# Rounding the later weights ahead from DRAM to DRAM, loading h first, and five and three PSUM banks in place of four and four

**Trace summary.** One profiled execution on the slowest core, in us unless ns is written; L12 is line 12 of the kernel. 1 busy time (PEld: TensorE's weight loads), 2 busy tenths in 40 slices (PEclk: granted clock), 3 DMA queues, 4 the chain that ended last, 5 costly groups with the idle time before them and its releaser, 6 DMA issues.

```text
span 3779.1 us, 85168 instructions; the slowest of 8 cores (3739.7 to 3779.1 us)
## 1 busy us (share of the span) xinstructions
PE 3035.4 (80%) x30256; PEld 1611.8 (43%) x30256; DVE 1821.8 (48%) x3277; ACT 1975.9 (52%) x3989; POOL 769.6 (20%) x1192
## 2 busy tenths in 40 slices
PE   4777978886887678888888898897789978898937
PEld 2334534443444334444444454454345435444413
DVE  2235636553654255446436554653565564456422
ACT  2345537543664356456546654754565665566423
POOL 3221223023202220222013204022202120301031
PEclk9989999998999889999998999999899989999968
DMA  9988888589746777766577648556877666754343
GB/s 157 158 180 171 186 215 227 127 174 212 203 134 168 204 194 167 175 210 197 152 201 196 170 145 236 157 157 202 190 159 194 209 185 159 219 185 142 121 141 128
DMA packets 250523, 671.63 MB, mean 178 GB/s; under 512 B 31360, under 2 KB 62592, under 8 KB 250112
## 3 DMA queue, kind: packets, MB, share of 16 engines
q0 software_dynamic: 88560, 255.19, 34.4%
q1 hardware_dynamic: 161552, 411.01, 33.6%
HBM read 683.71 MB, written 136.12 MB: 217 GB/s over the span
## 4 chain that ended last, share of the span: by engine, by line
PE 47%; DMA 22%; issue 11%; ACT 10%; DVE 6%; POOL 4%; ACTq 0%; SPq 0%; DVEq 0%; POOLq 0%
PE bank L543 12%; PE bank L524 9%; PE bank L529 8%; PE bank L553 7%; DMA f_wi<-ffn_win 5%; DMA h_s<-hp_t 4%; POOL hp_t L1376 3%; DMA f_wi<-win_s 2%; PE bank L749 2%; PE bank L494 2%; DMA f_wo<-ffn_wout 2%; DMA hp_t<-h_s 2%; DMA f_wo<-wout_s 2%; DMA m_w<-mix_s 1%; ACT f_sgb L782 1%
## 5 line engine op out<-in xcount | busy, mean ns | idle before, releaser
L524 PE MATMUL bank<-f_xn,f_wi 128*128 128x416 bf16 x3520 | 756.2, 361 | 261.1 <-DMA f_wi<-ffn_win 149.9
L543 PE MATMUL bank<-f_hidb,f_wo 128*128 128x416 bf16 x3520 | 697.4, 352 | 85.2 <-DMA f_wo<-wout_s 46.0
L529 PE MATMUL bank<-f_xn,f_wi 128*128 128x416 bf16 x3520 | 747.9, 359 | 11.8 <-DVE f_hidb L1082 7.4
L524 PEld LDWEIGHTS bank<-f_xn,f_wi 128*128 128x128 bf16 x3520 | 339.8, 102 | 578.9 <-issue 360.1
L1077 DVE TENSOR_TENSOR f_sgb<-f_sgb,bank 128x416 f32<-128x416 f32 x440 | 256.0, 582 | 543.9 <-ACT f_sgb L784 542.2
L543 PEld LDWEIGHTS bank<-f_hidb,f_wo 128*128 128x128 bf16 x3520 | 343.0, 101 | 380.0 <-issue 140.4
L529 PEld LDWEIGHTS bank<-f_xn,f_wi 128*128 128x128 bf16 x3520 | 347.3, 103 | 313.9 <-issue 88.3
L780 ACT ACTIVATE f_sgb<-bank 128x416 f32<-128x416 f32 x440 | 224.7, 511 | 322.6 <-PE bank L524 304.1
L553 PE MATMUL bank<-m_u,m_w 128*128 128x417 bf16 (+3 forms) x1840 | 366.2, 346 | 22.4 <-DVE m_u L1055 10.4
L1082 DVE TENSOR_TENSOR f_hidb<-f_sgb,bank 128x416 bf16<-128x416 f32 x440 | 256.7, 583 | 65.9 <-DVE f_sgb L1077 42.3
L782 ACT ACTIVATE f_sgb<-f_sgb 128x416 f32<-128x416 f32 x440 | 241.9, 550 | 42.3 <-ACT f_sgb L780 2.6
(11 more groups left out here) (199 smaller groups left out, 4154.1 us busy)
## 6 DMA issues: line engine op xcount, KB each, us to landing
f_wi<-win_s SPq DMA_DIRECT2D x286, 512.0 KB, 4.8
f_wi<-ffn_win POOLq DMA_DIRECT2D x154, 512.0 KB, 7.7
f_wo<-wout_s SPq DMA_DIRECT2D x208, 352.0 KB, 3.7
m_w<-mix_s SPq DMA_DIRECT2D x187, 256.0 KB, 4.5
win_s<-f_wi SPq DMA_DIRECT2D x88, 512.0 KB, 4.6
f_wo<-ffn_wout POOLq DMA_DIRECT2D x112, 352.0 KB, 6.5
h_s<-hp_t POOLq DMA_DIRECT2D x160, 208.0 KB, 4.5
hb<-h_s SPq DMA_DIRECT2D x20, 1664.0 KB, 12.7
```

What stands on the lines that cost most here:

```text
L524: ins = e.matmul(bk[:, 0:NB], lhsT=f_wi[:, n % 3, c, 0:128], rhs=f_xn[:, c, :], start=(c == 0), stop=(c == KC - 1))
L529: ins = e.matmul(bk[:, 0:NB], lhsT=f_wi[:, n % 3, c, 128:256], rhs=f_xn[:, c, :], start=(c == 0), stop=(c == KC - 1))
L543: ins = e.matmul(bk[:, 0:NB], lhsT=f_wo[:, n % 4, c, :], rhs=f_hid[:, half * 11 + c, :], start=(half + c == 0), stop=(half * 11 + c == JT ...
```

**Timings so far.**

| | before |
|---|---|
| median of 3 runs | 3791.16 us (3790.03 to 3824.01) |
| time of the profiled execution | 3780.71 us |
| span of its slowest core | 3779.1 us |
| TensorE matmul busy | 3035.4 us (80%) |
| ScalarE, VectorE, GpSimd busy | 1975.9, 1821.8, 769.6 us |
| mean granted TensorE clock | 0.917 |
| DMA bytes | 671.63 MB |
| casting loads of `f_wi`, `f_wo`, `m_w` | 154, 112, 123 |
| bf16 loads of `f_wi`, `f_wo`, `m_w` | 286, 208, 187 |

**Task.**

```python
def swiglu(x, w_in, w_out):
    gate, up = jnp.split(x @ w_in, 2, axis=-1)
    return (jax.nn.silu(gate) * up) @ w_out
...
    for l in range(DEPTH):
        g = norm_g[l]
        h = h + 0.5 * rms_norm(swiglu(rms_norm(h, g[0]), ffn1_w_in[l], ffn1_w_out[l]), g[1])
        m = hybrid_mixer(rms_norm(h, g[2]), mix_w_in[l], mix_w_out[l],
...
        h = h + rms_norm(m, g[3])
        h = h + 0.5 * rms_norm(swiglu(rms_norm(h, g[4]), ffn2_w_in[l], ffn2_w_out[l]), g[5])
    return h[:, N_META:]
```

**Patch.** The very first feed-forward and the first layer's mixer keep their scheme. All other weights (second feed-forward of layer 0, and everything of layer 1) are cast by DMAs from DRAM to DRAM in the software queue, at times set ahead of their first use, four of them in flight; every visit then loads bf16. The first block of h is loaded ahead of the constants, the first weight loads are issued ahead of GpSimd's memsets and small loads, the mixer's first weight loads after them, and TensorE waits for the ones alone at its start. The feed-forward's ring has five PSUM banks and the mixer's three.

```diff
@@ helpers @@
-def f_visit(k):
-def m_visit(i):
-def f_kept(k, x):
-def m_kept(i, x):
...
+def f_rounding(k, x):
     l, w, b = FF[k]
+    return rounding(b - 1, x) if (l, w) == (0, 0) else (False, False)
+
+
+def m_rounding(i, x):
+    return rounding(i - 1, x) if i < NBLK else (False, False)
+
+AHEAD = []
+for l, w in ((0, 1), (1, 0), (1, None), (1, 1)):
+    if w is None:
+        AHEAD += [("m", l, 0, x) for x in range(NTILE)]
+    else:
+        AHEAD += [("i", l, w, j) for j in range(JT)] + [("o", l, w, x) for x in range(2 * KC)]
+AHEAD_N = {u: n for n, u in enumerate(AHEAD)}
...
+def ahead_t(n):
+    kind, l, w, x = AHEAD[n]
+    if kind == "m":
+        return 1000.0 + 450.0 * x / NTILE
+    t0, t1 = {(0, 1): (170.0, 480.0), (1, 0): (520.0, 980.0), (1, 1): (1480.0, 2150.0)}[l, w]
+    return t0 + (t1 - t0) * (x if kind == "i" else JT + x / 2) / 30.0
@@ banks @@
-    F, M = Ring(banks[0:4]), Ring(banks[4:8])
+    F, M = Ring(banks[0:5]), Ring(banks[5:8])
@@ sp_program @@
+        def ready(*tile):
+            if tile in AHEAD_N:
+                n = AHEAD_N[tile]
+                q.wait_ge(f"ah{n % 4}", n)
+
+        def load_h(v):
...
+        load_h(0)
         e.dma_start(out=consts, in_=consts_d).then_inc(S["ld"], 16)
...
         def h_loads():
-            for v, (t, kind, n) in enumerate(PRE):
+            for v in range(1, len(PRE)):
                 yield h_load_t(v)
...
+                load_h(v)
@@ in_loads of sp_program (out_loads and mix_loads alike) @@
-                    cast, keep = rounding(f_visit(k), j)
+                    cast, keep = f_rounding(k, j)
...
-                        n0 = f_kept(k, j) * JT + j
+                        ready("i", l, w, j)
                         q.wait_ge("f_u", *divmod(n - 3, JT))
                         q.wait_ge(f"si{n % 3}", n - 3)
-                        q.wait_ge(f"si{n0 % 3}", n0)
+                        if (l, w) == (0, 0):
+                            n0 = (j % 2 + 1) * JT + j
+                            q.wait_ge(f"si{n0 % 3}", n0)
@@ pe_program @@
                     yield tp + 4.5
+                    q.wait_dma("lora_ld", 9 * NL)
+                    q.wait_ge("setup", 0)
+                    q.wait_ge("zero", 0)
                     q.wait_ge("lob", i)
...
-        q.wait_ge("setup", 0)
-        q.wait_ge("zero", 0)
-        q.wait_dma("lora_ld", 9 * NL)
+        q.wait_ge("ones", 0)
         interleave(pre(), post(), ffn_in(), ffn_out(), pairs(), groups(), chain(), groups_lc(), ends())
@@ pool_program @@
-        e.memset(ones_bf, 1.0).then_inc(*q.sig("zero", 1))
...
-                    yield t_in(*divmod(n - 2, JT)) if n > 2 else -200.0
+                    yield t_in(*divmod(n - 2, JT)) if n > 2 else -200.0 + n
...
-                    yield tile_t(i1, x1) + 1.0 if n > 3 else -180.0
+                    yield tile_t(i1, x1) + 1.0 if n > 3 else -40.0
...
+        def setup():
+            yield -165.0
+            e.memset(ones_bf, 1.0).then_inc(*q.sig("ones", 0))
...
+        def ahead():
+            for n, (kind, l, w, x) in enumerate(AHEAD):
+                yield ahead_t(n)
+                q.wait_ge(f"ah{n % 4}", n - 4)
+                if kind == "i":
+                    e.dma_start(out=win_s[l, w, x], in_=ffn_win[w][l, x]).then_inc(*q.dma(f"ah{n % 4}", n))
+                elif kind == "o":
+                    e.dma_start(out=wout_s[l, w, x // 2, x % 2], in_=ffn_wout[w][l, x // 2, x % 2]).then_inc(*q.dma(f"ah{n % 4}", n))
+                else:
+                    t = x if x >= MIXT else TILES[x]
+                    e.dma_start(out=mix_s[l, t], in_=mix_w[l, t]).then_inc(*q.dma(f"ah{n % 4}", n))
...
-        interleave(in_loads(), out_loads(), mix_loads(), post(), decay_ends())
+        interleave(setup(), in_loads(), out_loads(), mix_loads(), ahead(), post(), decay_ends())
```

More of the change, by code:

```diff
@@ L149, in rounding @@
     return visit <= 0 or (visit == 1 and x % 2 == 1), visit == x % 2
-def f_visit(k):
+def f_rounding(k, x):
     l, w, b = FF[k]
-    return b - 1 if (l, w) == (0, 0) else b
-def m_visit(i):
-    return i - 1 if i < NBLK else i - NBLK
-def f_kept(k, x):
-    l, w, b = FF[k]
-    return FF.index((l, w, x % 2 + (1 if (l, w) == (0, 0) else 0)))
-def m_kept(i, x):
[L168 to L173, removed]
+    return rounding(b - 1, x) if (l, w) == (0, 0) else (False, False)
[8 more added lines that the diff above has]
+AHEAD_N = {u: n for n, u in enumerate(AHEAD)}
+WI = load_table(NF * JT, 3, "wi", "ci", lambda n: f_rounding(n // JT, n % JT)[0])
+WO = load_table(NF * 2 * KC, 4, "wo", "co", lambda n: f_rounding(n // (2 * KC), n % (2 * KC))[0])
+MW = load_table(NM * NTILE, 4, "mw", "cm", lambda n: m_rounding(n // NTILE, n % NTILE)[0])
+def ahead_t(n):
[4 more added lines that the diff above has]
+    return t0 + (t1 - t0) * (x if kind == "i" else JT + x / 2) / 30.0
 def interleave(*streams):
@@ L241, in bank @@
         return self.place[key]
-DMA_SEMS = ("ld", "lora_ld", "hb", "hl0", "hl1", "hl2", "hl3", "hs0", "hs1", "hs2", "hs3", "wi0", "wi1", "wi2", "si0", "si1", "si2",
+DMA_SEMS = ("ah0", "ah1", "ah2", "ah3", "ld", "lora_ld", "hb", "hl0", "hl1", "hl2", "hl3", "hs0", "hs1", "hs2", "hs3", "wi0", "wi1", "wi2", "si0", "si1", "si2",
             "wo0", "wo1", "wo2", "wo3", "so0", "so1", "so2", "so3", "mw0", "mw1", "mw2", "mw3", "ci0", "ci1", "ci2", "co0", "co1", "co2", "co3", "cm0", "cm1", "cm2", "cm3", "sm0", "sm1", "sm2", "sm3")
@@ L258 @@
 SEMS = (
-    "setup", "zero", "npv", "clam", "p_sq", "p_ns", "p_u", "m_halo", "f_g", "f_u", "f_e1", "f_e2", "f_sg", "f_t", "f_hid", "f_o",
+    "setup", "ones", "zero", "npv", "clam", "p_sq", "p_ns", "p_u", "m_halo", "f_g", "f_u", "f_e1", "f_e2", "f_sg", "f_t", "f_hid", "f_o",
     "f_oc", "f_osq", "r_ns", "o_n", "h_add", "proj", "zt", "z", "lob", "lora", "kks", "bos", "pc", "prod", "mask", "mkt",
@@ L404, in sp_program @@
         q = Queue(e, S, counts, made)
+        def ready(*tile):
[3 more added lines that the diff above has]
+        def load_h(v):
+            t, kind, n = PRE[v]
+            b = block_of(kind, n)
+            c0, w = cols(b)
+            if v:
+                q.wait_ge("p_u", v - 1, KC - 1)
+            src = source(kind, n)
+            if src is None:
+                if b == 0:
+                    e.dma_start(out=hb[:, :, 0:NMETA], in_=metaT.rearrange("c p t -> p c t")).then_inc(*q.dma("hb", v))
+                    e.dma_start(out=hb[:, :, NMETA:NB], in_=xT[:, :, 0:NB - NMETA].rearrange("c p t -> p c t")).then_inc(*q.dma("hb", v))
+                else:
+                    e.dma_start(out=hb[:, :, 0:w], in_=xT[:, :, c0 - NMETA:c0 - NMETA + w].rearrange("c p t -> p c t")).then_inc(*q.dma("hb", v))
+            else:
+                for c in range(4, KC):
+                    q.wait_ge(f"hs{c % 4}", POST_N[src], c)
+                e.dma_start(out=hb[:, :, 0:w], in_=h_s[:, :, c0:c0 + w].rearrange("c p t -> p c t")).then_inc(*q.dma("hb", v))
+        load_h(0)
         e.dma_start(out=consts, in_=consts_d).then_inc(S["ld"], 16)
@@ L448, in out_loads @@
                     n = k * 2 * KC + x
-                    cast, keep = rounding(f_visit(k), x)
+                    cast, keep = f_rounding(k, x)
                     if keep:
@@ L456, in out_loads @@
                         yield t_out(k1, (x1 + 1) / 2)
-                        n0 = f_kept(k, x) * 2 * KC + x
+                        ready("o", l, w, x)
                         q.wait_ge("f_o", k1, x1)
                         q.wait_ge(f"so{n % 4}", n - 4)
-                        q.wait_ge(f"so{n0 % 4}", n0)
+                        if (l, w) == (0, 0):
+                            n0 = (x % 2 + 1) * 2 * KC + x
+                            q.wait_ge(f"so{n0 % 4}", n0)
                         e.dma_start(out=f_wo[:, n % 4].rearrange("p k c -> p (k c)"), in_=wout_s[l, w, x // 2, x % 2]).then_inc(S[WO[n][0]], 16)
@@ L468, in mix_loads @@
                     t = x if x >= MIXT else TILES[x]
-                    cast, keep = rounding(m_visit(i), x)
+                    cast, keep = m_rounding(i, x)
                     if keep:
@@ L476, in mix_loads @@
                         yield tile_t(i1, x1) + 1.0
-                        n0 = m_kept(i, x) * NTILE + x
+                        ready("m", l, 0, x)
                         q.wait_ge("proj", i1, x1)
                         q.wait_ge(f"sm{n % 4}", n - 4)
-                        q.wait_ge(f"sm{n0 % 4}", n0)
+                        if l == 0:
+                            n0 = (x % 2 + 1) * NTILE + x
+                            q.wait_ge(f"sm{n0 % 4}", n0)
                         e.dma_start(out=m_w[:, n % 4].rearrange("p k c -> p (k c)"), in_=mix_s[l, t]).then_inc(S[MW[n][0]], 16)
@@ L1316, in in_loads @@
                 for j in range(JT):
-                    if not rounding(f_visit(k), j)[0]:
+                    if not f_rounding(k, j)[0]:
                         continue
                     n = k * JT + j
```

(29 more changed lines are left out.)

**After the run.** Run time went up by 2.0%.

The changed kernel is slower: the ratio of its time to that of the kernel before is 1.0195, with a 95% interval of 1.0133 to 1.0257 (medians of all 4 runs each: 3876.38 and 3801.94 us); whether it is slower by more than 2% stays open. Ratios leave out the executions in which a die was slower at a lower granted clock, so they can differ a little from the ratio of the medians.

The account below looks back on a forecast made before the run. It took the casting DMA to bound the kernel until about 350 us, then TensorE, stopping for weights and banks. Terms -20 - 35 + 20 - 60 + 25 = -70 us gave 3720 us, range 3650 to 3800.

Parts of the forecast that it names:

- Weights rounded ahead relieve later waits: 60 us off: TensorE's weight waits: first visits read rounded tiles, so 60 of 178 us of waits go; some 100 us DMA time saved.
- The first rounding adds 110 us of DMA work between 350 and 680 us and costs 25: About 350 to 680 us, engines over 80% busy: rounding adds about 110 us of DMA work, 25 us given back.
- The start gives 20 us: Kernel start: weight loads go out some 17 us sooner, mixer tiles no longer precede the fourth feed-forward tile; 20 us off.
- The feed-forward's ring of five banks gives 35 us, the mixer's ring of three costs 20: PSUM banks: most of the gate matmul's 40.7 us wait goes, 35 off; mixer steps wait for banks, 20 added.
- The strongest way to the other side: GpSimd's queue: ahead casts hold up residual additions while mixer's short ring stalls TensorE; about 3850 us; slower by over 1%: 0.14.

**Why the prediction was wrong.**

The prediction said 3720 us, faster by 70, with 0.14 for slower by over 1%; the kernel became 2% slower. **The main cause is the DMAs that round weights ahead, from DRAM to DRAM. Those of layer 0's second feed-forward put 121 us of engine time into the third and fourth feed-forward units, where the DMA engines were already 76% busy, and the two units took 101 us longer, more than the whole 83.6 us lost. Further on, up to four of them in flight held up the weight loads of TensorE's ring of three tiles, so that only 27 us came back.** Each part shows in a run of its own: with neither layer 0's second nor layer 1's first feed-forward rounded ahead the ratio to the kernel before was 1.0041, and with no more than one DMA in flight, and nothing else changed, it was 0.9985, against 1.0195. With one in flight the two units still lost 93 us, and the units behind them made it up.

*Weights rounded ahead relieve later waits: 60 us off.* The mechanism exists, but with four in flight it is mostly cancelled. GpSimd's instructions run in one order; when it is late, as after a 10.80 us wait for a store, the rounding DMAs due go out half a microsecond apart, and a tile that TensorE needs lands behind them: one issued 1 us after a burst of four took 31.9 us to land. In the stretch of the last thirteen feed-forward units TensorE of core 0 waited 100.2 us for feed-forward weights in the kernel before, 105.0 us in the changed one and 40.4 us with one DMA in flight; the medians of the eight cores, with the mixer's weights, are 107.7, 93.5 and 46.6. The stretch took 2362.7, 2348.0 and 2291.8 us. So the step counted bytes and tiles, and left out when the DMAs are issued; the expected 60 us, and more, came only without the bursts. The DMA time that it counted as saved, some 100 us, was 57: the two queues' shares of the span were 68.0% of 3779.1 us before and 65.0% of 3866.2 us after.

*The first rounding adds 110 us of DMA work between 350 and 680 us and costs 25.* This step is the one that missed most. The added engine time was well sized: the pieces of the 22 input and 16 output tiles took 79.6 and 41.7 us of all sixteen engines, 121 us. Its cost was not 25 us but 101: the third and fourth feed-forward units took 491.1 us against 389.9. The prediction's own figures forbade 25. In the stretch that it named the kernel before had this on core 0 (the last two figures are the DMA share and the GB/s):

```profile
350.00:680.00 330.00, 280.06 (x2903) 149.17 (x2901) 174.34 (x319) 190.82 (x387) 82.68 (x130) 0.94 0.83 206
```

A share of 0.83 leaves 56 us idle in 330, so 110 us more must lengthen the stretch by 54, unless some of it moves out. In fact these DMAs were issued from 385 to 800 us. In the third and fourth units the engines had been busy for 76% of 390 us, which leaves 94 us idle, again less than what was added, and they stood at 86% when the stretch had grown to 491 us: on average they were never filled. With these casts taken out, the two units took 394 us. Neither rounding DMAs in pieces of at most 4 KB (497 us), nor one of them in flight (483 us), nor four banks for each ring (492 us) brought them back, which leaves the volume; that it is the volume is shown by what it isn't, and no run varied the amount in steps.

In the changed kernel these two parts add up: 10.8 us come from the first two units and 101.2 from the next two, and the later units gave back 27.2 us, which comes to 84.8 us, against 83.6 in the spans. With one in flight the later units give back 111.6 us (40.7 and 70.9).

The Trainium skill, "DMA: Bandwidth & Descriptors", section "Anatomy of one DMA", says that DMA engines don't wait on semaphores: any wait is in the issuing sequencer, and the engines consume what is queued. The trace agrees, by the 10.80 us that GpSimd stood waiting for a store to land and the four DMAs that followed within 2.5 us. By the section "Queues, rings and completion order" of the same page an engine goes round between its queues a packet at a time, from which one would work out that smaller pieces let a load through sooner; the trace agrees with the turns, by the 128 packets of the software queue and 129 of the hardware queue in the 15 us behind a burst. What pieces of at most 4 KB changed is another matter: in the third and fourth units the landing of a rounded tile went from 11.5 to 9.9 us and the time not down at all (496.7 us against 491.1), while the last thirteen units were 29 us shorter.

*The start gives 20 us.* Wrong in sign. The first feed-forward matmul came at 49.4 us instead of 29.8, since with seven casting weight tiles issued at the same time h landed 25.2 us after its issue, and the last of the constants, which now stood behind h, 30.2 us after theirs; before, these were 12.6 and 3.8 us. With the order of before put back the matmul came at 28.3 us and the first unit ended 10.5 us sooner. The wait of 17.1 us for the fourth weight tile did go, as forecast; the longest wait for an input tile in the first 190 us was 2.0 us on core 0. The prediction took the weights' lead for free, and didn't ask what they share the engines with.

*The feed-forward's ring of five banks gives 35 us, the mixer's ring of three costs 20.* Nearly right in TensorE's waits: 36 us and 29 us. With four and four banks the kernel's time didn't change beyond its interval.

*The strongest way to the other side* named the right culprit, rounding casts in GpSimd's queue, but by another road: it had the residual additions held up and the mixer's short ring stall. Its 3850 us lie near the measured time, but by luck: with four banks for the mixer the time stayed the same, and the waits of TensorE that grew most were those for weight loads of the other queue.

**What to carry to other kernels.**

Work moved ahead of its use on a DMA must be counted in the stretch into which it is moved: with 24% of 390 us idle, 121 us more engine time cost 101 us. Background DMAs that an in-order engine issues between other duties can bunch up when that engine is late (here 30 to 41% of their gaps were under 2 us), so bound the number in flight, here to one. Look at the size of their pieces too, where the engines take turns between queues packet by packet. In this kernel such a bound only won back what the change had lost (0.9985): the place of the earliest set has to be mended besides, and no run did both. And at a start in which everything waits for the first input and its constants, nothing large should be issued beside them.

**What the runs showed of the hardware.**

A cast on the way is paid by what it reads: in units 3 and 4 of the kernel before, a packet of 4096 written bytes had a median of 324 ns in the casting loads from float32 and of 159 ns in the bf16 loads. The software queue as such is not what costs: its float32 packets of 4992 bytes, h without a cast, had a median of 192 ns. A contiguous cast of a [128, 2048] tile from DRAM to DRAM was cut into 16 pieces of 32,768 written bytes, of 3.62 us each on average; for the eight packets of a casting load of a tile of the same size the engine took 3.1 us (8 times 0.388) in these units of the kernel before. Going from DRAM to DRAM instead of into SBUF therefore saved nothing on the cast itself.

The engines took packets from the two queues in turn, whatever their size: 128 and 129 in 15 us behind a burst, of which the software queue's held 2.10 MB and the hardware queue's 0.26 MB.
